# Splitting a LayerNorm's normalize steps over ScalarE, GpSimd and VectorE in an eight-core backbone step

## The chip, the cores and the metric

The program runs on all 8 cores of one Trainium2 chip. Every core runs the same instructions on its own data, with no exchange between cores. The metric is the device time in microseconds of the slowest core; lower is better. Engine names are those of the profile: PE is TensorE's matmul, PEld its weight load, DVE is VectorE, ACT is ScalarE, POOL is GpSimd, SP is SyncE, which here only issues DMAs.

## What is computed

One inference step of a two-layer diffusion backbone, run by each core for two groups of 1024 tokens of 1024 features, first the context group P and then the sample group S. Layer 0 joins a state-space path and differential attention; layer 1 mixes tokens by Fourier transforms. Around both layers stand the two LayerNorm forms that the change touches:

```python
def _ln(x):
    mu = jnp.mean(x, -1, keepdims=True)
    var = jnp.mean(jnp.square(x - mu), -1, keepdims=True)
    return (x - mu) * lax.rsqrt(var + LN_EPS)

def _modulate_input(x, cond, w_mod_l, b_mod_l):
    m = jax.nn.silu(cond) @ w_mod_l + b_mod_l
    shift, scale, gate = jnp.split(m[:, None, :], 3, axis=-1)
    return _ln(x) * (1.0 + scale) + shift, gate

def _post_norm(x, gate, out, ln_g_l, ln_b_l):
    return _ln(ALPHA * x + gate * out) * ln_g_l + ln_b_l
```

## The kernel before

The kernel is a list of instructions. `A(engine, emit, r, w)` appends one, and a tracker turns the keys that it reads (`r`) and writes (`w`) into semaphore waits. Each engine then runs its own instructions strictly in the order of that list, so an instruction that waits holds back everything behind it on its engine. DMAs are issued in the same lists: those of `"sp"` on SyncE, those of `"pool"` on GpSimd. Nothing reorders the list.

The 1024 tokens of a group are eight tiles of 128 tokens, each 128x1024 in float32. A LayerNorm of a tile is one chain: `ln_stats` (L478) takes two `bn_stats` and a `bn_aggr` on DVE, a square root on ACT and a reciprocal on DVE; then three DVE instructions over the whole tile subtract the mean and multiply by the reciprocal root, multiply by a row vector, and add a row vector. `ln_mod_T` (L486) does this for a layer's input, writes the bf16 tile `hb`, has PE transpose it (L498) and ACT copy it into `hT` (L500), from which all matmuls of the layer read. `post_norm` (L502) does it for a layer's output and writes the float32 tile `ost`.

These chains run in three stages for each group, with all 64 LayerNorms of the program in them (32 of each form):
- the opening stage of layer 0, in `run_group`: load a tile `xt`, `ln_mod_T`, eight times;
- the stage between the layers, in `out_proj_postnorm` with `sink0`: load `xt`, add it (L909), `post_norm`, store, `ln_mod_T` of the result, eight times;
- the closing stage, `out_proj_postnorm` with `sink1`: load `xt`, add it, `post_norm`, store, eight times.

Ahead of the first and second stage, `mod_vectors` (L456) computes the row vectors `mrep` (shift, 1+scale, gate): it loads the condition `cc`, makes `screp` of it, and for twelve slices loads 1 MB of weights `wmod`, does eight matmuls (L471) and adds a slice of the bias `brep` (L473), one buffer that SP reloads every second slice (L468). All weights come through `wload` (L448), which issues the DMA from POOL into one of six buffers `wr0` to `wr5`:

```python
        i = self.nxt("wr", 6)
        ...
        self.A("pool", lambda e: e.dma_start(out=view, in_=srcv), w=[f"wr{i}"], dk=f"wr{i}")
```

So POOL can issue a load for a later stage as soon as a buffer is free, provided that nothing ahead of it in POOL's list waits. Besides these loads POOL had one kind of work: a copy of the state in the scan of the state-space path (L622), which ACT does for the other half of the partitions (L621).

Of the kernel before, what the change touches and what calls it, by code (L numbers as in the profile page):

```python
# [7 lines left out]
F32 = mybir.dt.float32  # L8
BF16 = mybir.dt.bfloat16
ALU = mybir.AluOpType  # L10
AF = mybir.ActivationFunctionType
# [5 lines left out]
LN_EPS = 1e-5  # L17
# [126 lines left out]
def phase0(nc, dr, sems):  # L144
    tr = Tracker(sems)
    es = contextlib.ExitStack()
    with es:
# [6 lines left out]

        def A(eng, fn, r=(), w=(), dk=None):
            return tr.add(eng, fn, reads=r, writes=w, dma_key=dk)
# [42 lines left out]

        A("sp", lambda e: e.dma_start(out=identf[:], in_=dr["ident"]), w=["identf"], dk="identf")  # L200
        A("sp", lambda e: e.dma_start(out=maskF[:], in_=dr["maskF"]), w=["maskF"], dk="maskF")
        A("sp", lambda e: e.dma_start(out=maskB[:], in_=dr["maskB"]), w=["maskB"], dk="maskB")
        A("dve", lambda e: e.tensor_copy(out=identb[:], in_=identf[:]), r=["identf"], w=["identb"])
        for i, (src, dst, dn) in enumerate([("lam_re", LR, "LR"), ("lam_im", LI, "LI")]):
            A("sp", lambda e, i=i, src=src: e.dma_start(out=lin[i][:], in_=dr[src].rearrange("d g p -> g d p")),
              w=[f"lin{i}"], dk=f"lin{i}")
# [154 lines left out]
class Main:  # L361
# [10 lines left out]
    def A(self, eng, fn, r=(), w=(), dk=None):  # L372
        return self.tr.add(eng, fn, reads=r, writes=w, dma_key=dk)
# [6 lines left out]
    def alloc(self, es):  # L380
        nc = self.nc

        def sb(name, shape, dt):
            return es.enter_context(nc.sbuf_tensor("m_" + name, shape, dt))

        def ps(name, shape, dt):
            return es.enter_context(nc.psum_tensor("m_" + name, shape, dt))
        self.hT = sb("hT", [128, 8, 1024], BF16)
        self.AB = sb("AB", [128, 16384], BF16)
        self.C = sb("C", [128, 16384], BF16)  # L390
        self.T = sb("T", [128, 16384], BF16)
        self.wr = [sb(f"wr{i}", [128, 2048], BF16) for i in range(6)]
        self.mrep = sb("mrep", [128, 3072], F32)
        self.brep = sb("brep", [128, 512], F32)
        self.lngr = sb("lngr", [128, 1024], F32)
        self.lnbr = sb("lnbr", [128, 1024], F32)
        self.xt = [sb(f"xt{i}", [128, 1024], F32) for i in range(2)]
        self.xn = sb("xn", [128, 1024], F32)
        self.hb = [sb(f"hb{i}", [128, 1024], BF16) for i in range(2)]
        self.tmp = [sb(f"tmp{i}", [128, 512], F32) for i in range(4)]  # L400
        self.ost = [sb(f"ost{i}", [128, 1024], F32) for i in range(2)]
        self.stats = sb("stats", [128, 2, 6], F32)
        self.mv = sb("mv", [128, 2], F32)
        self.rstd = sb("rstd", [128, 1], F32)
        self.identf = sb("identf", [128, 128], F32)
        self.identb = sb("identb", [128, 128], BF16)
        self.onesb = sb("onesb", [128, 128], BF16)
        self.onesf = sb("onesf", [128, 128], F32)
        self.pswf = sb("pswf", [128, 128], F32)
        self.pswb = sb("pswb", [128, 128], BF16)  # L410
        self.A8 = sb("A8", [128, 2, 64], F32)
        self.nlam = sb("nlam", [128, 1], F32)
        self.subg = sb("subg", [128, 1], F32)
        self.bglu = sb("bglu", [128, 8], F32)
        self.bfno = sb("bfno", [128, 16], F32)
        self.cc = sb("cc", [128, 8], F32)
        self.sc = sb("sc", [128, 8], F32)
        self.screp = sb("screp", [128, 8, 128], BF16)
        self.st = sb("st", [128, 2, 32, 4], F32)
        self.zz = sb("zz", [128, 2, 32, 4], F32)  # L420
        self.q1 = sb("q1", [128, 2, 32, 4], F32)
        self.q2 = sb("q2", [128, 2, 32, 4], F32)
        self.a8r = sb("a8r", [128, 2, 32, 4], F32)
        self.a8i = sb("a8i", [128, 2, 32, 4], F32)
        self.epsc = sb("epsc", [128, 1], F32)
        self.fin = sb("fin", [128, 2, 4, 64], F32)
        self.pf = [ps(f"pf{i}", [128, 512], F32) for i in range(6)]
        self.pt = [ps(f"pt{i}", [128, 8, 128], BF16) for i in range(2)]
# [48 lines left out]

    def ln_stats(self, src, skey):  # L478
        A = self.A
        for c in range(2):  # L480
            A("dve", lambda e, c=c: e.bn_stats(out=self.stats[:, c, :], in_=src[:, c * 512:(c + 1) * 512]), r=[skey], w=["stats"])  # L481
        A("dve", lambda e: e.bn_aggr(out=self.mv[:], in_=self.stats[:]), r=["stats"], w=["mv"])  # L482
        A("act", lambda e: e.activation(out=self.rstd[:], in_=self.mv[:, 1:2], func=AF.Sqrt, bias=LN_EPS, scale=1.0), r=["mv"], w=["rstd"])  # L483
        A("dve", lambda e: e.reciprocal(out=self.rstd[:], in_=self.rstd[:]), r=["rstd"], w=["rstd"])

    def ln_mod_T(self, src, skey, tt):  # L486
        A = self.A
        self.ln_stats(src, skey)
        b = self.nxt("hb", 2)
        hb = self.hb[b]  # L490
        A("dve", lambda e: e.tensor_scalar(out=self.xn[:], in0=src[:], scalar1=self.mv[:, 0:1], scalar2=self.rstd[:, 0:1],
                                           op0=ALU.subtract, op1=ALU.mult), r=[skey, "mv", "rstd"], w=["xn"])
        A("dve", lambda e: e.tensor_tensor(out=self.xn[:], in0=self.xn[:], in1=self.mrep[:, 1024:2048], op=ALU.mult), r=["xn", "mrep"], w=["xn"])
        A("dve", lambda e: e.tensor_tensor(out=hb[:], in0=self.xn[:], in1=self.mrep[:, 0:1024], op=ALU.add), r=["xn", "mrep"], w=[f"hb{b}"])  # L494
        pi = self.nxt("pt", 2)
        pt = self.pt[pi]
        for kt in range(8):
            A("pe", lambda e, kt=kt: e.transpose(pt[:, kt, :], hb[:, kt * 128:(kt + 1) * 128], self.identb[:]),  # L498
              r=[f"hb{b}", "identb"], w=[f"pt{pi}"])
        A("act", lambda e: e.activation(out=self.hT[:, :, tt * 128:(tt + 1) * 128], in_=pt[:], func=AF.Copy), r=[f"pt{pi}"], w=["hT"])  # L500

    def post_norm(self, zt, zkey, dst, dkey):  # L502
        A = self.A
        self.ln_stats(zt, zkey)
        A("dve", lambda e: e.tensor_scalar(out=self.xn[:], in0=zt, scalar1=self.mv[:, 0:1], scalar2=self.rstd[:, 0:1],
                                           op0=ALU.subtract, op1=ALU.mult), r=[zkey, "mv", "rstd"], w=["xn"])
        A("dve", lambda e: e.tensor_tensor(out=self.xn[:], in0=self.xn[:], in1=self.lngr[:], op=ALU.mult), r=["xn", "lngr"], w=["xn"])
        A("dve", lambda e: e.tensor_tensor(out=dst, in0=self.xn[:], in1=self.lnbr[:], op=ALU.add), r=["xn", "lnbr"], w=[dkey])

    def fence(self, reads, writes):  # L510
        if not hasattr(self, "_dummy"):
# [689 lines left out]
```

How the kernel before makes its waits and increments, by code:

```python
    def emit_engine(self, eng, e):  # L85
        waited = {}
        for (oe, emit, deps, token) in self.ops:
            if oe != eng:
                continue
            need = {}
            for (sid, val, sem, inc, deng) in deps:
                if deng == "pe" and eng == "pe":
                    continue
                if sid not in need or need[sid][0] < val:
                    need[sid] = (val, sem)
            for sid, (val, sem) in need.items():
                if waited.get(sid, 0) >= val:
                    continue
                e.wait_ge(sem, val)
                waited[sid] = val
            emit(e).then_inc(token[2], token[3])
# [9 lines left out]
    def final_waits(self, e, tokens):  # L111
        need = {}
        for (sid, val, sem, inc, deng) in tokens:
            if sid not in need or need[sid][0] < val:
                need[sid] = (val, sem)
        for sid, (val, sem) in need.items():
            e.wait_ge(sem, val)
```

## Time and profile before

| | us |
|---|---|
| three runs, median (lowest to highest) | 4239.37 (4237.51 to 4242.22) |
| the profiled execution's own time | 4243.98 |
| span of that execution on the slowest core (core 6) | 4242.4 |
| spans of all cores | 4209.6 to 4242.4 |
| busy in that span: PE | 2015.1 (47%) |
| DVE | 1489.0 (35%) |
| ACT | 1288.4 (30%) |
| POOL | 511.6 (12%) |

The span reaches from the first to the last instruction of the slowest core; the execution's own time holds 1.6 us more. No engine is busy throughout: the program is a succession of stages, and each has its own limit. So a share of the span says little about a change, and the stages with the LayerNorms have to be read by themselves.

### The profile page before, as it was taken

How to read it: one execution, taken by the hardware profiler on the slowest of the kernel's cores; microseconds unless marked ns; L12 is line 12 of the kernel's file. 1: busy time of each engine (PE TensorE's matmuls, PEld its weight loads, DVE VectorE, ACT ScalarE, POOL GpSimd, SP SyncE). 2: the span in 40 equal slices, each digit the busy share in tenths (PEclk: the TensorE clock that was granted, in tenths of full speed). 3: DMA queues.
4: the chain of work that ended last, by engine and by line, in shares of the span. 5: the costliest groups of instructions: out<-in, count | busy, mean ns of one | idle time of the engine just before them, and what ended most of it. 6: DMA issues, size and time to landing. Idle time of an engine off the chain costs nothing.

```text
span 4242.4 us, 44984 instructions; the slowest of 8 cores (4209.6 to 4242.4 us)
## 1 busy us (share of the span) xinstructions
PE 2015.1 (47%) x13926; PEld 1138.4 (27%) x13926; DVE 1489.0 (35%) x3032; ACT 1288.4 (30%) x2113; POOL 511.6 (12%) x612
## 2 busy tenths in 40 slices
PE   0032410565666418896140020167777670288990
PEld 0021310233335303345130010123333260033470
DVE  2962366222222351113345636422322228010114
ACT  2010456653442003210024353455565501022100
POOL 0000135100000000120002303210000010100110
PEclk9955655776667759998565555589998885699995
DMA  2048100532234543486611020242113262511862
GB/s 25 0 116 123 34 28 23 65 38 38 40 45 48 92 93 35 40 80 88 107 59 21 1 50 1 40 48 23 20 19 33 20 88 90 76 18 11 75 63 74
DMA packets 468603, 210.83 MB, mean 50 GB/s; under 512 B 343184, under 2 KB 443280, under 8 KB 468112
## 3 DMA queue, kind: packets, MB, share of 16 engines
q0 software_dynamic: 343808, 110.38, 25.2%
q1 hardware_dynamic: 116336, 97.04, 8.4%
q8 instruction: 116, 1.90, 0.2%
q10 hardware_dynamic: 8224, 0.52, 0.1%
q14 instruction: 119, 0.97, 0.1%
HBM read 282.29 MB, written 35.98 MB: 75 GB/s over the span
## 4 chain that ended last, share of the span: by engine, by line
PE 39%; DVE 22%; DMA 10%; issue 9%; ACT 9%; DVEq 1%; POOL 1%; SPq 0%; ACTq 0%; POOLq 0%
PE m_pf L896 6%; PE m_pf L988 5%; PE m_pf L755 4%; PE m_pf L968 3%; DMA m_brep<-bmod 3%; PE m_pf L944 3%; PE m_pf L993 3%; PE m_pf L857 3%; DVE m_q L626 2%; DVE m_zz L631 2%; DVE m_st L628 2%; PE m_pf L859 2%; PE m_pf L845 2%; DVE m_stats L481 2%; DVE m_q L627 2%
## 5 line engine op out<-in xcount | busy, mean ns | idle before, releaser
L622 POOL CAST m_T<-m_st 64x64 bf16<-64x64 f32 (+1 forms) x320 | 248.9, 778 | 713.9 <-DVE m_st L628 331.9
L621 ACT ACTIVATE m_T<-m_st 64x64 bf16<-64x64 f32 (+1 forms) x320 | 209.9, 656 | 333.3 <-DVE m_st L628 314.3
L653 PE MATMUL m_pf<-m_T 128*128 128x128 bf16 x256 | 41.6, 308 | 525.2 <-POOL m_T L622 525.2
L896 PE MATMUL m_pf<-m_wr,m_C 128*128 128x128 bf16 x4096 | 233.7, 221 | 9.6 <-DVE m_dummy L513 9.6
L896 PEld LDWEIGHTS m_pf<-m_wr,m_C 128*128 128x128 bf16 x4096 | 233.1, 99 | 12.8 <-issue 12.8
L988 PE MATMUL m_pf<-m_AB,m_wr 128*128 128x512 bf16 x1024 | 231.4, 379 | 1.7 <-ACT m_AB L972 1.7
L855 ACT ACTIVATE m_AB<-m_pf 128x512 bf16<-128x512 f32 (+1 forms) x448 | 219.6, 534 | 19.9 <-PE m_pf L845 11.3
L857 PE MATMUL m_pf<-m_AB 128*128 128x512 bf16 (+1 forms) x448 | 172.3, 385 | 112.2 <-ACT m_AB L855 93.9
L755 PE MATMUL m_pf<-m_hT,m_wr 128*128 128x512 bf16 x768 | 200.5, 420 | 27.3 <-DMA m_wr<-win_e 19.6
L954 DVE CAST m_T<-m_pf 128x512 bf16<-128x512 f32 x64 | 44.2, 691 | 441.1 <-PE m_pf L951 416.3
L471 PE MATMUL m_pf<-m_wr,m_screp 128*128 128x256 bf16 x384 | 72.9, 371 | 237.7 <-DVE m_screp L461 147.5
L498 PE MATMUL m_pt<-m_identb,m_hb 128*128 128x128 bf16 x256 | 32.4, 306 | 318.8 <-DVE m_hb L494 283.2
L864 DVE TENSOR_TENSOR m_tmp<-m_pf,m_tmp 128x256 f32<-128x256 f32 (+1 forms) x96 | 49.3, 513 | 369.3 <-ACT m_tmp L863 369.3
L453 POOL DMA_DIRECT2D m_wr<-win_e x88 | 77.6, 887 | 815.4 <-PE m_pf L755 603.2
L859 PE MATMUL m_pf<-m_AB,m_onesb 128*128 128x512 bf16 (+1 forms) x448 | 175.0, 391 | 0.0
L653 PEld LDWEIGHTS m_pf<-m_T 128*128 128x128 bf16 x256 | 31.8, 146 | 525.9 <-issue 525.9
L944 PE MATMUL m_pf<-m_hT,m_wr 128*128 128x512 bf16 x512 | 118.3, 391 | 107.8 <-DMA m_wr<-win_o 106.7
L845 PE MATMUL m_pf<-m_AB 128*128 128x512 bf16 (+1 forms) x448 | 153.7, 402 | 23.2 <-DVE m_ost L810 13.4
L968 PE MATMUL m_pf<-m_C,m_T 128*128 128x512 bf16 (+1 forms) x768 | 147.1, 343 | 20.5 <-ACT m_T L956 16.7
L997 DVE SCALAR_TENSOR_TENSOR m_C<-m_pf,m_bfno,m_tmp 128x512 bf16<-128x512 f32 x64 | 48.1, 751 | 288.2 <-PE m_pf L988 196.9
L483 ACT ACT_TABLE_LOAD x6 | 7.7, 1283 | 450.4 <-DVE m_mv L482 450.4
L872 PE MATMUL m_pf<-m_tmp,m_onesf 128*128 128x256 f32 (+1 forms) x96 | 67.3, 803 | 157.4 <-DVE m_tmp L869 157.4
(248 smaller groups left out, 4031.5 us busy)
## 6 DMA issues: line engine op xcount, KB each, us to landing
m_wr<-wmod POOLq DMA_DIRECT2D x48, 512.0 KB, 11.4
m_wr<-win_e POOLq DMA_DIRECT2D x80, 256.0 KB, 5.6
m_wr<-wfno POOLq DMA_DIRECT2D x32, 512.0 KB, 6.6
m_xt<-xp SPq DMA_DIRECT2D x16, 512.0 KB, 5.1
m_T<-s_opW SPq DMA_DIRECT2D x32, 256.0 KB, 2.7
m_T<-s_opQ SPq DMA_DIRECT2D x32, 256.0 KB, 2.7
m_wr<-wout_e POOLq DMA_DIRECT2D x16, 512.0 KB, 8.0
x1s<-m_ost SPq DMA_DIRECT2D x16, 512.0 KB, 3.2
```

Of the source, the lines that this page charges most:

```text
L621: A("act", lambda e, cf=cf: e.activation(out=Sb[0:64, :, :, cf], in_=self.st[0:64, :, :, 0:ns], func=AF.Copy), r=["st"], w=["Sb0"])
L622: A("pool", lambda e, cb_=cb_: e.tensor_copy(out=Sb[64:128, :, :, cb_], in_=self.st[64:128, :, :, 0:ns]), r=["st"], w=["Sb1"])
L755: A("pe", lambda e, p=p, kt=kt, wv=wv, ts=ts: e.matmul(p[:], lhsT=wv[:, kt, :], rhs=self.hT[:, kt, ts], start=(kt == 0), stop=(kt == 7)), ...
L845: A("pe", lambda e, p2=p2, kbase=kbase, m=m: e.matmul(p2[:, 0:nq], lhsT=kT[:, kbase:kbase + 128], rhs=qTm[m][:, qs], start=True, stop=True ...
L855: A("act", lambda e, p2=p2, pti=pti, nq=nq: e.activation(out=PT[pti][:, 0:nq], in_=p2[:, 0:nq], func=AF.Exp, scale=0.125), r=[f"pf{pj}"], ...
L857: A("pe", lambda e, vt=vt, pti=pti, nq=nq, kb=kb: e.matmul(po[:, 0:nq], lhsT=vh[:, vt, :], rhs=PT[pti][:, 0:nq], start=(kb == 0), stop=(kb ...
L859: A("pe", lambda e, pti=pti, nq=nq, kb=kb: e.matmul(pz[:, 0:nq], lhsT=self.onesb[:], rhs=PT[pti][:, 0:nq], start=(kb == 0), stop=(kb == nk ...
L896: A("pe", lambda e, p=p, t4=t4, tt=tt, kt=kt, wv=wv: e.matmul(p[:, t4 * 128:(t4 + 1) * 128], lhsT=yT[:, kt, tt * 128:(tt + 1) * 128], rhs= ...
L944: A("pe", lambda e, p=p, kt=kt, kt2=kt2, ts=ts, wv=wv: e.matmul(p[:], lhsT=wv[:, kt, kt2 * 128:(kt2 + 1) * 128], rhs=self.hT[:, kt, ts], s ...
L968: A("pe", lambda e, p=p, tt=tt, tl=tl, f2=f2, co=co, tab=tab, ks=ks, nk1=nk1, n=n: e.matmul(p[:, 0:nk1], lhsT=ucs[:, tt, co + f2 * 128:co ...
L988: A("pe", lambda e, p=p, kt=kt, wf=wf, ts=ts: e.matmul(p[:], lhsT=wf[:, kt, :], rhs=mixedT[:, kt, ts], start=(kt == 0), stop=(kt == 15)), ...
L993: A("pe", lambda e, p2=p2, kt=kt, wz=wz, ts=ts: e.matmul(p2[:], lhsT=wz[:, kt, :], rhs=self.hT[:, kt, ts], start=(kt == 0), stop=(kt == 7) ...
```

## The change

Scratch tiles that were single become pairs, used in turn: `xn`, `stats`, `mv`, `rstd`. A new DVE instruction computes `nmr`, minus mean times reciprocal root, 128x1. The subtract-and-multiply moves from DVE to ACT as an `Identity` activation with `scale=rstd` and `bias=nmr`. The multiplication by the row vector moves from DVE to POOL. The addition stays on DVE.

```diff
-        self.xn = sb("xn", [128, 1024], F32)
+        self.xn = [sb(f"xn{i}", [128, 1024], F32) for i in range(2)]
...
-        self.stats = sb("stats", [128, 2, 6], F32)
-        self.mv = sb("mv", [128, 2], F32)
-        self.rstd = sb("rstd", [128, 1], F32)
+        self.stats = [sb(f"stats{i}", [128, 2, 6], F32) for i in range(2)]
+        self.mv = [sb(f"mv{i}", [128, 2], F32) for i in range(2)]
+        self.rstd = [sb(f"rstd{i}", [128, 1], F32) for i in range(2)]
+        self.nmr = [sb(f"nmr{i}", [128, 1], F32) for i in range(2)]
...
     def ln_stats(self, src, skey):
         A = self.A
+        b = self.nxt("lnb", 2)
+        stats, mv, rstd, nmr = self.stats[b], self.mv[b], self.rstd[b], self.nmr[b]
+        k = f"ln{b}"
...
+        A("dve", lambda e: e.reciprocal(out=rstd[:], in_=rstd[:]), r=[k + "r"], w=[k + "r"])
+        A("dve", lambda e: e.tensor_scalar(out=nmr[:], in0=mv[:, 0:1], scalar1=-1.0, scalar2=rstd[:, 0:1], op0=ALU.mult, op1=ALU.mult),
+          r=[k + "m", k + "r"], w=[k + "n"])
+        return rstd, nmr, [k + "r", k + "n"]
 
     def ln_mod_T(self, src, skey, tt):
         A = self.A
-        self.ln_stats(src, skey)
+        rstd, nmr, lk = self.ln_stats(src, skey)
         b = self.nxt("hb", 2)
         hb = self.hb[b]
-        A("dve", lambda e: e.tensor_scalar(out=self.xn[:], in0=src[:], scalar1=self.mv[:, 0:1], scalar2=self.rstd[:, 0:1],
-                                           op0=ALU.subtract, op1=ALU.mult), r=[skey, "mv", "rstd"], w=["xn"])
-        A("dve", lambda e: e.tensor_tensor(out=self.xn[:], in0=self.xn[:], in1=self.mrep[:, 1024:2048], op=ALU.mult), r=["xn", "mrep"], w=["xn"])
-        A("dve", lambda e: e.tensor_tensor(out=hb[:], in0=self.xn[:], in1=self.mrep[:, 0:1024], op=ALU.add), r=["xn", "mrep"], w=[f"hb{b}"])
+        xb = self.nxt("xn", 2)
+        xn = self.xn[xb]
+        A("act", lambda e: e.activation(out=xn[:], in_=src[:], func=AF.Identity, bias=nmr[:, 0:1], scale=rstd[:, 0:1]), r=[skey] + lk, w=[f"xn{xb}"])
+        A("pool", lambda e: e.tensor_tensor(out=xn[:], in0=xn[:], in1=self.mrep[:, 1024:2048], op=ALU.mult), r=[f"xn{xb}", "mrep"], w=[f"xn{xb}"])
+        A("dve", lambda e: e.tensor_tensor(out=hb[:], in0=xn[:], in1=self.mrep[:, 0:1024], op=ALU.add), r=[f"xn{xb}", "mrep"], w=[f"hb{b}"])
```

`post_norm` is changed in the same three lines, with `lngr` and `lnbr` in the place of the two parts of `mrep`, and with `dst` in the place of `hb`.

How the change stands in the engines' lists is seen at two places. The first is DVE's list in the closing stage, one tile and the start of the next; before, it read:

```order
L909 SCALAR_TENSOR_TENSOR m_AB<-m_xt,m_AB 128x1024
L481 BN_STATS m_stats<-m_AB 128x6 x2
L482 BN_AGGR m_mv<-m_stats 128x2
L484 RECIPROCAL m_rstd<-m_rstd 128x1
L505 TENSOR_SCALAR m_xn<-m_AB,m_mv,m_rstd 128x1024
L507 TENSOR_TENSOR m_xn<-m_xn,m_lngr 128x1024
L508 TENSOR_TENSOR m_ost<-m_xn,m_lnbr 128x1024
L909 SCALAR_TENSOR_TENSOR m_AB<-m_xt,m_AB 128x1024
```

The same place of DVE's list after the change:

```order
L918 SCALAR_TENSOR_TENSOR m_AB<-m_xt,m_AB 128x1024
L485 BN_STATS m_stats<-m_AB 128x6 x2
L486 BN_AGGR m_mv<-m_stats 128x2
L488 RECIPROCAL m_rstd<-m_rstd 128x1
L489 TENSOR_SCALAR m_nmr<-m_mv,m_rstd 128x1
L517 TENSOR_TENSOR m_ost<-m_xn,m_lnbr 128x1024
L918 SCALAR_TENSOR_TENSOR m_AB<-m_xt,m_AB 128x1024
```

Two instructions over the tile have left DVE and a small one has come; the tile's addition (L508, now L517) still stands ahead of everything of the next tile.

The second place is POOL's list from the last weights of group P to the scan of group S (`wout_o` are the weights ahead of the closing stage of P, `wmod` those of `mod_vectors` of S, `win_e` those of the first matmuls behind the opening stage of S). Before:

```order
L453 DMA m_wr<-wfno 128x16x128
L453 DMA m_wr<-win_o 128x8x128
L453 DMA m_wr<-wout_o 128x16x128 x8
L453 DMA m_wr<-wmod 128x8x256 x12
L453 DMA m_wr<-win_e 128x8x256 x4
L622 CAST m_T<-m_st 64x64 x256
```

After:

```order
L454 DMA m_wr<-wfno 128x16x128
L454 DMA m_wr<-win_o 128x8x128
L454 DMA m_wr<-wout_o 128x16x128 x8
L516 TENSOR_TENSOR m_xn<-m_xn,m_lngr 128x1024 x8
L454 DMA m_wr<-wmod 128x8x256 x12
L501 TENSOR_TENSOR m_xn<-m_xn,m_mrep 128x1024 x8
L454 DMA m_wr<-win_e 128x8x256 x4
L631 CAST m_T<-m_st 64x64 x256
```

The eight multiplications of a stage now stand ahead of the loads for the stage behind it. In the opening stage of P they stand in the same way between its `wmod` and its `win_e`. In the stage between the layers they stand behind the `wmod` loads and ahead of the tables of the Fourier path, which already waited for a DVE instruction (a fence, L513) that is listed behind that stage.

## Rows read from the trace of the kernel before

**Rows 1.** Windows of group P's three LayerNorm stages: busy us by engine, granted clock, DMA.

```profile
392.00:443.40 51.40, 7.08 (x56) 5.42 (x56) 39.52 (x57) 9.29 (x16) 0.00 (x0) 0.50 0.20 65
...
1449.00:1557.20 108.20, 7.08 (x56) 5.42 (x56) 89.75 (x122) 11.69 (x24) 0.00 (x0) 0.50 0.26 76
...
1975.00:2070.40 95.40, 0.43 (x8) 0.25 (x5) 50.70 (x65) 2.91 (x9) 0.87 (x1) 0.53 0.27 83
```

**Rows 2.** Timeline, one tile of S's closing stage: start, us, engine, [idle before].

```profile
4161.38 0.16 DVE L484 RECIPROCAL m_rstd<-m_rstd 128x1 f32<-128x1 f32 x1 [0.40 <-ACT m_rstd L483]
4161.65 0.81 DVE L505 TENSOR_SCALAR m_xn<-m_AB,m_mv,m_rstd 128x1024 f32<-128x1024 f32 x1
4162.56 1.23 DVE L507 TENSOR_TENSOR m_xn<-m_xn,m_lngr 128x1024 f32<-128x1024 f32 x1
4163.96 1.23 DVE L508 TENSOR_TENSOR m_ost<-m_xn,m_lnbr 128x1024 f32<-128x1024 f32 x1 [0.17 <-DVE m_xn L507]
4165.32 0.34 SPq L1047 DMA_DIRECT2D ys<-m_ost  x1
4165.76 0.38 SPq L908 DMA_DIRECT2D m_xt<-x1s  x1
4170.10 1.23 DVE L909 SCALAR_TENSOR_TENSOR m_AB<-m_xt,m_AB 128x1024 f32<-128x1024 f32 x1 [4.92 <-DMA m_xt<-x1s]
```

**Rows 3.** Timeline, P's opening stage: one tile's last addition, the next tile's statistics.

```profile
404.24 1.23 DVE L494 TENSOR_TENSOR m_hb<-m_xn,m_mrep 128x1024 bf16<-128x1024 f32 x1
405.38 1.49 DVE L481 BATCH_NORM_STATS2 m_stats<-m_xt 128x6 f32<-128x512 f32 x2
```

**Rows 4.** Groups by line and shape: ACT and POOL; busy us, mean ns | idle before.

```profile
L863 ACT ACTIVATE m_tmp<-m_tmp 128x256 f32<-128x256 f32 x64 | 26.6, 416 | 6.2 <-ACT m_tmp L862 0.4
L863 ACT ACTIVATE m_tmp<-m_tmp 128x512 f32<-128x512 f32 x32 | 20.1, 629 | 2.9
L862 ACT ACTIVATE m_tmp<-m_pf 128x512 f32<-128x512 f32 x32 | 19.1, 597 | 35.8 <-PE m_pf L859 34.4 <-PE m_pf L845 1.4
L874 ACT ACTIVATE m_tmp<-m_pf,m_epsc 128x512 f32<-128x512 f32 x16 | 11.0, 687 | 72.5 <-PE m_pf L872 72.5
L621 ACT ACTIVATE m_T<-m_st 64x256 bf16<-64x256 f32 x64 | 85.0, 1328 | 75.0 <-DVE m_st L628 75.0
L622 POOL CAST m_T<-m_st 64x256 bf16<-64x256 f32 x64 | 108.6, 1696 | 263.3 <-DVE m_st L605 108.8 <-DVE m_st L628 107.7 <-PE m_pf L582 46.8
```

**Rows 5.** Timeline of the scan in P: handovers between DVE and POOL.

```profile
541.13 0.42 DVE L628 TENSOR_TENSOR m_st<-m_q 128x256 f32<-128x256 f32 x1 [0.24 <-POOL m_T L622]
...
541.69 1.74 POOL L622 CAST m_T<-m_st 64x256 bf16<-64x256 f32 x1 [0.79 <-DVE m_st L628]
...
543.67 0.42 DVE L628 TENSOR_TENSOR m_st<-m_q 128x256 f32<-128x256 f32 x1 [0.25 <-POOL m_T L622]
```

**Rows 6.** Timeline around P's last opening tile: its addition, and PE's first matmul.

```profile
442.22 1.23 DVE L494 TENSOR_TENSOR m_hb<-m_xn,m_mrep 128x1024 bf16<-128x1024 f32 x1 [0.53 <-DVE m_xn L493]
...
446.03 14.19 PE L549 MATMUL m_pf<-m_wr,m_hT 128*128 128x256 bf16 x102 [1.43 <-ACT m_hT L500]
```

**Rows 7.** Timeline: loads of win_o behind the Fourier tables, and PE's first use.

```profile
1572.93 5.28 POOL L453 DMA_DIRECT2D m_wr<-win_o  x6
...
1585.63 9.92 PE L944 MATMUL m_pf<-m_hT,m_wr 128*128 128x512 bf16 x32 [27.24 <-DMA m_wr<-win_o]
```

**Rows 8.** Timeline, P's closing stage to S's mod_vectors: last addition, first matmul, POOL.

```profile
2069.09 1.23 DVE L508 TENSOR_TENSOR m_ost<-m_xn,m_lnbr 128x1024 f32<-128x1024 f32 x1 [0.17 <-DVE m_xn L507]
...
2077.42 6.35 PE L471 MATMUL m_pf<-m_wr,m_screp 128*128 128x256 bf16 x32 [101.99 <-DVE m_screp L461]
...
2079.89 0.87 POOL L453 DMA_DIRECT2D m_wr<-wmod  x1 [102.98 <-PE m_pf L471]
```

**Rows 9.** Chain that ended last: bias loads, P's layer 0 (two), then layer 1.

```profile
355.83 8.89 DMA m_brep<-bmod
365.98 12.33 DMA m_brep<-bmod
...
1438.50 3.60 DMA m_brep<-bmod
1443.27 4.14 DMA m_brep<-bmod
```

**Rows 10.** Groups by line and shape: table loads and root on ACT, P and S.

```profile
L483 ACT ACT_TABLE_LOAD x6 | 7.7, 1283 | 450.4 <-DVE m_mv L482 450.4
L483 ACT ACTIVATE m_rstd<-m_mv 128x1 f32<-128x1 f32 x64 | 12.9, 201 | 274.6 <-DVE m_mv L482 274.5
```

More of the change, by code:

```diff
@@ L479, in ln_stats @@
         A = self.A
+        b = self.nxt("lnb", 2)
+        stats, mv, rstd, nmr = self.stats[b], self.mv[b], self.rstd[b], self.nmr[b]
+        k = f"ln{b}"
         for c in range(2):
-            A("dve", lambda e, c=c: e.bn_stats(out=self.stats[:, c, :], in_=src[:, c * 512:(c + 1) * 512]), r=[skey], w=["stats"])
-        A("dve", lambda e: e.bn_aggr(out=self.mv[:], in_=self.stats[:]), r=["stats"], w=["mv"])
-        A("act", lambda e: e.activation(out=self.rstd[:], in_=self.mv[:, 1:2], func=AF.Sqrt, bias=LN_EPS, scale=1.0), r=["mv"], w=["rstd"])
@@ L484, in ln_stats @@
-        A("dve", lambda e: e.reciprocal(out=self.rstd[:], in_=self.rstd[:]), r=["rstd"], w=["rstd"])
+            A("dve", lambda e, c=c: e.bn_stats(out=stats[:, c, :], in_=src[:, c * 512:(c + 1) * 512]), r=[skey], w=[k + "s"])
+        A("dve", lambda e: e.bn_aggr(out=mv[:], in_=stats[:]), r=[k + "s"], w=[k + "m"])
+        A("act", lambda e: e.activation(out=rstd[:], in_=mv[:, 1:2], func=AF.Sqrt, bias=LN_EPS, scale=1.0), r=[k + "m"], w=[k + "r"])
+        A("dve", lambda e: e.reciprocal(out=rstd[:], in_=rstd[:]), r=[k + "r"], w=[k + "r"])
@@ L503, in post_norm @@
         A = self.A
[L504 to L508, printed above, removed]
+        rstd, nmr, lk = self.ln_stats(zt, zkey)
+        xb = self.nxt("xn", 2)
+        xn = self.xn[xb]
+        A("act", lambda e: e.activation(out=xn[:], in_=zt, func=AF.Identity, bias=nmr[:, 0:1], scale=rstd[:, 0:1]), r=[zkey] + lk, w=[f"xn{xb}"])
+        A("pool", lambda e: e.tensor_tensor(out=xn[:], in0=xn[:], in1=self.lngr[:], op=ALU.mult), r=[f"xn{xb}", "lngr"], w=[f"xn{xb}"])
+        A("dve", lambda e: e.tensor_tensor(out=dst, in0=xn[:], in1=self.lnbr[:], op=ALU.add), r=[f"xn{xb}", "lnbr"], w=[dkey])
     def fence(self, reads, writes):
```

## The prediction, made before the changed kernel was run

> **What bounds the kernel now.** I first read the page for the shares, then the busy time by stage for the stages that hold the 64 LayerNorms, then the order of instructions inside one tile. In group P these stages are three windows of 51.4, 108.2 and 95.4 us [rows 1], 255 us together; the three of group S are alike, so about 510 us of the 4242 us span are at stake. The reader is to see how little else happens in them: PE is busy 7 us of 51, ACT 9 us, POOL nothing, and DVE 77% of the first window, 83% of the second and 53% of the third. So there is no other engine's work behind which a longer LayerNorm could hide, and idle engines to which work could go.
>
> One tile of the closing stage shows why DVE is only half busy there [rows 2]. The reciprocal ends at 4161.54, the three passes over the tile follow one another at distances of about 0.1 to 0.2 us, the result is stored, and only behind that store does SP issue the load of the next tile, on which DVE then waits 4.92 us. That is a strictly serial loop, and whatever is added between reciprocal and addition is added to the time. In the opening stage [rows 3] the next tile's statistics start at 405.38, when the addition of 404.24 (1.23 us) has just run out: DVE goes from tile to tile without a pause other than that for the root. The stage between the layers is the two chains one behind the other.
>
> **The change part by part.** The question that decides is whether DVE has something to do while ACT and POOL work on its tile. The order of the lists answers it: the tile's addition still stands ahead of the next tile's statistics, and an engine runs its list in order. So DVE stops at the addition, POOL's product is awaited at once, and no second tile is ever in work. The pairs of scratch tiles are therefore costed at nothing: they remove waits between tiles that a single in-order engine never had (the idle time ahead of the normalize step is a 0.11 us distance, [rows 2]). What the change does is to replace, in one serial chain, two DVE steps by three steps on three engines, with handovers.
>
> What is removed: from the end of the reciprocal (4161.54) to the start of the addition (4163.96) 2.42 us [rows 2].
>
> What takes its place, for one LayerNorm:
> - a distance of 0.11 us and the new `nmr`, a 128x1 DVE instruction like the reciprocal, 0.16 us [rows 2];
> - the handover DVE to ACT. DVE to POOL takes 0.14 us in the scan (541.55 to 541.69, [rows 5]); I take 0.14;
> - the Identity on ACT. 128x256 takes 416 ns and 128x512 takes 629 ns for float32 in SBUF, so 0.832 ns a column, and 1024 columns would take 629 + 512 x 0.832 = 1055 ns. A bias that is a column of its own costs 687 - 597 = 90 ns [rows 4]. No row has a scale that is one; bounds are nothing and another 90. I take 90 for each, as it is the same kind of operand: 1.235 us;
> - the handover ACT to POOL, taken as 0.14;
> - the product on POOL. No row has a POOL instruction with two inputs. The nearest on POOL is the copy of the scan: 1696 ns, where ACT takes 1328 for the mirror image of it on the other partitions, a ratio of 1.277 [rows 4]. Both write that copy scattered, so its own rate (1696 x 4 = 6.78 us for 1024 columns) is the upper bound. The same ratio put to ACT's rate for a contiguous tile gives 1024 x 0.832 x 1.277 = 1.09 us, with ACT's start (416 - 256 x 0.832 = 203 ns) 1.29 us: the lower bound, as if the second input cost nothing. I assume that two inputs are read one after the other: 0.20 + 2 x 1.09 = 2.38 us. It is nearer to the lower bound because the tile is contiguous, like the ACT rows;
> - the handover POOL to DVE: 543.43 to 543.67, 0.24 us [rows 5].
>
> The product is the one term where a page speaks against this change. DVE does it in 1.23 us [rows 2], and the trace has no POOL row for it. The Trainium skill's page "GPSIMD Engine Reference", section "Performance versus the Vector engine", calls GpSimd the wrong choice for ordinary elementwise work and gives 4497 ns for a float32 add of two inputs over 2048 columns; half of that is an estimate of 2.25 us for this tile, and the whole sum would be 8 us lower by it. No run so far shows which of the two holds.
>
> The chain becomes 0.11 + 0.16 + 0.14 + 1.235 + 0.14 + 2.38 + 0.24 = 4.41 us instead of 2.42, and 64 x 1.99 = **127 us** are added. All 64 lie on the path by [rows 1 to 3]. The square root still meets the copy into `hT` on ACT in the opening stage as before, since both follow the addition.
>
> **POOL's list.** The products also stand ahead of weight loads that POOL used to issue during the LayerNorms.
> - Opening stages: the four `win_e` loads now follow the eighth product. From that product to PE's first matmul there are 0.24 + (446.03 - 442.22) = 4.05 us without a wait for weights [rows 6]. A load of this shape that was issued with others behind it let PE start 1585.63 - 1572.93 = 12.70 us later [rows 7]. So 8.65 us are exposed, 17.3 in both groups. Bounds: nothing, if a single load lands in 4 us, and 8.65.
> - `mod_vectors` of S: before, six `wmod` loads had been issued long before, as POOL had been idle for 103 us when the seventh came [rows 8]. Now the first follows the last product, and 0.24 + (2077.42 - 2069.09) = 8.57 us cover it; 12.70 - 8.57 = 4.1 us are exposed. It is PE that is late next, and with it the first bias load.
> - In return, `mod_vectors` of P no longer shares the DMA engines with `win_e`. Its last two bias loads, on which DVE waits, took 8.89 and 12.33 us; those of layer 1, with no load behind them, 3.60 and 4.14 [rows 9]. At most 13.5 us come back. I count the last one only, 8.2 us, since `wmod` loads still run beside the other. In S nothing comes back, as its `wmod` loads themselves come later.
> - Between the layers nothing changes: the tables already waited for a DVE fence listed behind that stage. After the closing stage of S no loads follow.
>
> Together 17.3 + 4.1 - 8.2 = 13 us.
>
> The sum is 127 + 13 = 140 us. The span of 4242.4 becomes 4382, the profiled execution of 4243.98 becomes 4384; the median of the runs is 4.6 us below that execution, so **4380 us**.
>
> **The rivals.**
> *DVE's work as the bound (faster).* If DVE were the limit and found other work during ACT's and POOL's steps, each LayerNorm would lose the 2.42 us and gain 0.27 of `nmr`: 64 x 2.15 = 138 us less, 4102 us. The 77 and 83% busy time of [rows 1] speaks for it. It needs instructions of another tile between `nmr` and the addition on DVE, at least 4.1 us of them; DVE's list has none. From the other side, POOL's product would have to take under 2.38 - 1.99 = 0.39 us for no change.
>
> *Table loads on ACT (slower still).* If Identity did not belong to the table that the root has loaded, every LayerNorm would reload twice: 64 x 2 x 1.283 = 164 us, some 4544 us; one of the two hidden behind the statistics, 4462. Against it: the root ran 64 times with 6 table loads [rows 10], although a plain copy into `hT` stands between the roots of 32 of them. The Trainium skill's page "ScalarE: Activation LUTs", section "Table sets: the hidden batching unit", says that identity and copy are in every set; for the copy the trace agrees, for Identity no run shows it yet.
>
> *POOL at its copy's rate (slower still).* At 6.78 us for the product the sum is 64 x 4.40 = 282 us higher, 4660 us. For it: it is the only POOL row; against it: ACT needs 1328 ns for the same copy, but only 416 for 256 contiguous columns.
>
> **How the numbers follow.** The forecast, the serial chain with a product between 1.29 and 3.6 us, has 0.85; a product slower than that 0.06; table loads 0.05; faster 0.03; no change 0.01. 0.2% (8 us) is about what a measurement of this kernel can tell from no change. The low end is the product's lower bound, 64 x 1.09 = 70 us below the forecast, 4310, less a few microseconds for weights that land in time: 4305. The high end is a product half as slow again as taken, 3.57 us: 64 x 1.19 = 76, 4456, rounded to 4455; beyond it lie the slower rivals. So slower 0.96, same 0.01, faster 0.03.
>
> **What would show it.** Right: DVE idle ahead of both additions, about 4 us each, ended by POOL; the closing stage's tile at some 14.2 us instead of 12.2; DVE's busy time down by 64 x (0.81 + 1.23 - 0.16) = 120 us while the span grows; POOL busy some 150 us more; PE waiting for `win_e` at its first matmuls in both groups. Wrong: statistics of the next tile running before the addition, more than a few table loads ahead of Identity, a product near 1.3 or above 3.6 us, or POOL and DVE overlapping at all in these stages.

## The result, and the profile after

The changed kernel takes 4360.9 us, median of 10 runs; the kernel before took 4244.3 us, median of 10 runs beside them. The ratio is 1.0284, 95% interval 1.0269 to 1.0300: slower by about 120 us. 4380 us had been forecast, in a range of 4305 to 4455. Executions in which one die ran at a lower clock are left out of all ratios and of the single times told below, so a ratio is not always that of the medians told beside it.

The head of the page after, span and busy time, shows DVE relieved and everything else as it was or busier:

```profile
span 4359.3 us, 45268 instructions; the slowest of 8 cores (4334.1 to 4359.3 us)
...
PE 2015.9 (46%) x13926; PEld 1137.0 (26%) x13926; DVE 1372.4 (31%) x2968; ACT 1367.5 (31%) x2177; POOL 662.2 (15%) x676
```

DVE has lost 116.6 us of busy time, ACT has gained 79.1 and POOL 150.6, and the span is 116.9 us longer. The windows of group P's three LayerNorm stages, after, answer to [rows 1]; the columns are the same:

```profile
382.30:449.50 67.20, 7.08 (x56) 5.42 (x56) 24.94 (x49) 19.20 (x24) 20.07 (x10) 0.50 0.16 49
1457.50:1597.80 140.30, 7.08 (x56) 5.42 (x56) 60.58 (x106) 31.52 (x40) 37.40 (x16) 0.50 0.20 66
2012.60:2124.60 112.00, 0.00 (x0) 0.00 (x0) 35.53 (x57) 12.82 (x17) 20.12 (x10) 0.52 0.20 66
```

The stages grew by 15.8, 32.1 and 16.6 us (the third window of before begins 1.4 us ahead of its first sum, that of after 0.2). DVE was 77, 83 and 53% busy in them and is now 37, 43 and 32% busy; no other engine has become busy enough to be the limit. The work of the three engines does not lie side by side: in the whole trace no POOL product overlaps a DVE instruction. One tile of group S's closing stage in the timeline after, which answers to [rows 2], shows why:

```profile
4278.65 0.16 DVE L488 RECIPROCAL m_rstd<-m_rstd 128x1 f32<-128x1 f32 x1 [0.45 <-ACT m_rstd L487]
4278.92 0.21 DVE L489 TENSOR_SCALAR m_nmr<-m_mv,m_rstd 128x1 f32<-128x1 f32 x1
4279.28 1.24 ACT L515 ACTIVATE m_xn<-m_AB,m_nmr,m_rstd 128x1024 f32<-128x1024 f32 x1 [0.74 <-DVE m_nmr L489]
4280.66 2.34 POOL L516 TENSOR_TENSOR m_xn<-m_xn,m_lngr 128x1024 f32<-128x1024 f32 x1 [11.84 <-ACT m_xn L515]
4283.11 1.23 DVE L517 TENSOR_TENSOR m_ost<-m_xn,m_lnbr 128x1024 f32<-128x1024 f32 x1 [3.97 <-POOL m_xn L516]
4284.41 0.34 SPq L1056 DMA_DIRECT2D ys<-m_ost  x1
4284.85 0.38 SPq L917 DMA_DIRECT2D m_xt<-x1s  x1
```

Each start lies just behind the end of the row above it. From the end of the reciprocal to the start of the addition 4.30 us pass, where it was 2.42. DVE stands still for 3.97 us of them, and its idle time is ended by POOL. The groups by line and shape, after, show that all 64 LayerNorms are like this one (busy us, mean ns | idle before and what ended it):

```profile
L515 ACT ACTIVATE m_xn<-m_AB,m_nmr,m_rstd 128x1024 f32<-128x1024 f32 x32 | 39.6, 1239 | 23.1 <-DVE m_nmr L489 23.1
L487 ACT ACT_TABLE_LOAD x6 | 7.7, 1283 | 428.5 <-DVE m_mv L486 428.5
L501 POOL TENSOR_TENSOR m_xn<-m_xn,m_mrep 128x1024 f32<-128x1024 f32 x32 | 74.8, 2337 | 239.4 <-ACT m_xn L500 239.4
L516 POOL TENSOR_TENSOR m_xn<-m_xn,m_lngr 128x1024 f32<-128x1024 f32 x32 | 74.8, 2337 | 420.4 <-ACT m_xn L515 420.4
L502 DVE TENSOR_TENSOR m_hb<-m_xn,m_mrep 128x1024 bf16<-128x1024 f32 x32 | 39.2, 1225 | 128.2 <-POOL m_xn L501 128.2
L517 DVE TENSOR_TENSOR m_ost<-m_xn,m_lnbr 128x1024 f32<-128x1024 f32 x32 | 39.2, 1225 | 128.8 <-POOL m_xn L516 128.8
L489 DVE TENSOR_SCALAR m_nmr<-m_mv,m_rstd 128x1 f32<-128x1 f32 x64 | 13.7, 214 | 6.8
```

DVE waits 128.2 + 128.8 = 257 us for POOL in 64 additions, 4.0 us each. The loads on the chain that ended last, after, show what became of the traffic around these stages:

```profile
358.96 6.61 DMA m_brep<-bmod
366.81 3.50 DMA m_brep<-bmod
448.07 9.80 DMA m_wr<-win_e
...
2125.14 12.63 DMA m_cc<-csmp
...
2250.60 8.19 DMA m_wr<-win_e
```

The two bias loads answer to [rows 9], where they took 8.89 and 12.33 us. The two waits for `win_e` are new.

### The profile page after: what moved, and what is told of

Read it like the earlier page. It is cut to its first block, busy times and chain, and to the rows that moved or that the text cites. A ratio compares the mean times of both kernels' runs of the same rounds, so it can differ in the third digit from the quotient of the medians.

```text
span 4359.3 us, 45268 instructions; the slowest of 8 cores (4334.1 to 4359.3 us)
## 1 busy us (share of the span) xinstructions
PE 2015.9 (46%) x13926; PEld 1137.0 (26%) x13926; DVE 1372.4 (31%) x2968; ACT 1367.5 (31%) x2177; POOL 662.2 (15%) x676
## 4 chain that ended last, share of the span: by engine, by line
PE 38%; DVE 19%; ACT 11%; DMA 10%; issue 10%; POOL 4%; DVEq 1%; ACTq 0%; SPq 0%; POOLq 0%
PE m_pf L905 5%; PE m_pf L997 5%; PE m_pf L764 4%; PE m_pf L977 3%; PE m_pf L953 3%; DMA m_brep<-bmod 3%; PE m_pf L1002 3%; PE m_pf L866 3%; DVE m_q L635 2%; DVE m_zz L640 2%; DVE m_st L637 2%; PE m_pf L868 2%; POOL m_xn L516 2%; PE m_pf L854 2%; POOL m_xn L501 2%
## 5 line engine op out<-in xcount | busy, mean ns | idle before, releaser
L662 PEld LDWEIGHTS m_pf<-m_T 128*128 128x128 bf16 x256 | 31.6, 145 | 526.6 <-issue 526.6
L854 PE MATMUL m_pf<-m_AB 128*128 128x512 bf16 (+1 forms) x448 | 153.0, 401 | 24.1 <-DVE m_ost L819 13.6
```

Source lines behind the costliest of these rows:

```text
L854: A("pe", lambda e, p2=p2, kbase=kbase, m=m: e.matmul(p2[:, 0:nq], lhsT=kT[:, kbase:kbase + 128], rhs=qTm[m][:, qs], start=True, stop=True ...
```

## The experiments

Theory A is the prediction's: the loss is the longer serial chain, because each addition stands in DVE's list ahead of the next tile's work. Rival C is that the weight loads held back in POOL's list make the loss. Rival D came up on the way: that POOL and DVE slow each other down as soon as they work at the same time. The first four runs take the change apart.

**Pairs alone.** All passes stay on DVE; only the pairs of scratch tiles remain of the change. Against the changed kernel:

```diff
-        A("act", lambda e: e.activation(out=xn[:], in_=src[:], func=AF.Identity, bias=nmr[:, 0:1], scale=rstd[:, 0:1]), r=[skey] + lk, w=[f"xn{xb}"])
-        A("pool", lambda e: e.tensor_tensor(out=xn[:], in0=xn[:], in1=self.mrep[:, 1024:2048], op=ALU.mult), r=[f"xn{xb}", "mrep"], w=[f"xn{xb}"])
+        A("dve", lambda e: e.tensor_scalar(out=xn[:], in0=src[:], scalar1=mv[:, 0:1], scalar2=rstd[:, 0:1], op0=ALU.subtract, op1=ALU.mult), r=[skey] + lk, w=[f"xn{xb}"])
+        A("dve", lambda e: e.tensor_tensor(out=xn[:], in0=xn[:], in1=self.mrep[:, 1024:2048], op=ALU.mult), r=[f"xn{xb}", "mrep"], w=[f"xn{xb}"])
```

> Only the pairs of scratch tiles (xn, stats, mv, rstd); all three passes over the tile stay on VectorE, as before the change. Theory A (one serial chain in VectorE's list; pairs remove no wait): 4240 us, within 0.2% of the kernel before. Rival B (the pairs do remove waits between tiles, and the split hides it): more than 0.2% faster, up to 64 x 0.1 = 6 us and more.

Measured against the kernel before: 1.0011 (0.9998 to 1.0024). The pairs bring and cost nothing that can be told.

**ScalarE alone, GpSimd alone.** One run keeps the Identity on ACT and puts the product back on DVE, the other keeps the product on POOL and puts the subtract-and-multiply back on DVE.

```diff
-        A("pool", lambda e: e.tensor_tensor(out=xn[:], in0=xn[:], in1=self.lngr[:], op=ALU.mult), r=[f"xn{xb}", "lngr"], w=[f"xn{xb}"])
+        A("dve", lambda e: e.tensor_tensor(out=xn[:], in0=xn[:], in1=self.lngr[:], op=ALU.mult), r=[f"xn{xb}", "lngr"], w=[f"xn{xb}"])
```

> Normalize on ScalarE as Identity, product back on VectorE. Theory A: from reciprocal to addition 0.11 + 0.21 (nmr) + 0.15 + 1.24 + 0.10 + 1.23 + 0.11 = 3.15 us instead of 2.4, so 64 x 0.75 = 48 us over before, 4288 us. Rival C (the loss is made by GpSimd's list, in which products stand ahead of weight loads, not by the chain): no product is in that list here, so 4240 us, as before.

```diff
-        A("act", lambda e: e.activation(out=xn[:], in_=zt, func=AF.Identity, bias=nmr[:, 0:1], scale=rstd[:, 0:1]), r=[zkey] + lk, w=[f"xn{xb}"])
+        A("dve", lambda e: e.tensor_scalar(out=xn[:], in0=zt, scalar1=mv[:, 0:1], scalar2=rstd[:, 0:1], op0=ALU.subtract, op1=ALU.mult), r=[zkey] + lk, w=[f"xn{xb}"])
```

> Normalize back on VectorE, product on GpSimd. Theory A: 0.11 + 0.81 + 0.14 + 2.34 + 0.10 = 3.50 us instead of 2.4, so 64 x 1.1 = 70 us, less some 7 us that the later weight loads gave back in the changed kernel: 4303 us. Rival C: the whole loss of the change, 4360 us, since all products stand in GpSimd's list.

Measured: 1.0126 (1.0107 to 1.0146) and 1.0167 (1.0151 to 1.0183); at 4244 us that is 53 and 71 us, together 124, about the whole loss. Theory A had expected 48 and 63. The second number is the difference of the two engines on the same product, 64 x (2.337 - 1.225) = 71 us. In the first, the group of the product shows what DVE now waits for:

```profile
L501 DVE TENSOR_TENSOR m_xn<-m_xn,m_mrep 128x1024 f32<-128x1024 f32 x32 | 39.2, 1226 | 46.6 <-ACT m_xn L500 46.6
```

46.6 / 32 = 1.46 us, the Identity with its two handovers, for the 0.81 us that it took away and 0.21 of `nmr` beside it.

**Weight loads ahead of the products.** The changed kernel, with `win_e` and the first six `wmod` loads of S listed ahead of the products of the stage before them; `wload` then hands out the load that is already listed.

```diff
+        elif not self.last_group:
+            for n in range(6):
+                self.early[("wmod", 0, n)] = self.wload(dr["wmod"][0][:, n * 256:(n + 1) * 256], 8, 256)
...
+        for cb in range(4):
+            self.early[("win_e", cb)] = self.wload(dr["win_e"][:, cb * 256:(cb + 1) * 256], 8, 256)
```

> The changed kernel with the four win_e loads listed ahead of the products of the opening stage, and the first six wmod loads of S ahead of those of P's closing stage. Theory A: the matmuls behind the opening stages start some 6 and 4.5 us sooner, the bias loads of P lose their 9.7 us again, the condition's load of S is back from 12.6 to 4 us: within 0.3% of the changed kernel's 4361 us, either way. Rival C: most of the loss is back, under 4300 us.

Measured: 1.0299 (1.0282 to 1.0315), where the changed kernel itself has 1.0284 (1.0269 to 1.0300). The edit does what it should: in its trace PE's first matmuls behind the opening stages wait for ACT's `hT` and no longer for `win_e`. P's last bias load takes 11.65 us again, and nothing comes back in all, so rival C falls.

**The overlapping order.** If the order in DVE's list is the cause, another order should turn the loss into a gain. These kernels list the next tile's front (sum, statistics, root, `nmr`, Identity, product) ahead of the addition of the tile before; a third `xn` tile lies in a part of the tile `T` that is free in these stages. The same order was run with the passes split over three engines, all on DVE, and with the Identity alone on ACT.

```diff
-            self.ln_mod_T(xt, f"xt{b}", tt)
+            st = self.mod_head(xt, f"xt{b}")
+            if tt > 0:
+                self.mod_tail(prev, tt - 1)
+            prev = st
...
+        cur = front(0)
...
+            nx = front(tt + 1) if tt < 7 else None
...
+            self.post_tail(cur, ost[:], f"ost{oi}")
```

`front` is the sum and `ln_head`, which goes as far as the product; `mod_tail` and `post_tail` begin with the addition.

> The change's split over three engines, but listed so that VectorE takes the next tile's statistics (and in the two later stages the next tile's load and sum) ahead of a tile's addition; three xn tiles. Theory A (the loss is the serial list): VectorE's own work per LayerNorm is about 4.1 us with its waits for the root, so the opening tile takes some 4.2 us instead of 8.2 (16 tiles, -64 us against the changed kernel), the stage between the layers 9.6 instead of 17.2 (16 tiles, -120), the closing stage 6 instead of 14.2, because the next load is also issued ahead of the store (16 tiles, -130): about 4050 us, faster than both kernels. Rival D (a GpSimd product blocks VectorE when they overlap): VectorE's passes grow by up to 2.3 us for each product, 64 x 2.3 = 147 us, and the time is near 4200 us.

> The same list order with all three passes on VectorE, as before the change. It says what order alone gives. Theory A: VectorE is the bound with some 6 us for a LayerNorm: the opening tile 5.9 instead of 6.3, the middle 13 instead of 13.2, the closing one 7.4 instead of 12.2: about 4150 us, so the split is worth about 100 us once its steps overlap. Rival D: not slower than the split version in the same order.

> The same list order, normalize on ScalarE, product on VectorE. Theory A: VectorE has 1.33 us more for a LayerNorm than in the split version, 5.4 instead of 4.1, so 64 x 1.33 = 85 us slower than it, about 4135 us. Rival D: as fast as the split version or faster, because nothing on GpSimd overlaps with VectorE.

Measured: 0.9888 (0.9727 to 1.0049), 0.9982 (0.9962 to 1.0001) and 1.0096 (1.0031 to 1.0161). All three missed what was expected, by some 80 to 150 us, and the first came near the 4200 us that rival D had named. A further run puts the order and the early weight loads together:

> The split in the overlapping order, with the weight loads listed ahead of the products. Theory A: within 0.4% of the overlapping split version, either way, since what the matmuls gain behind the opening stages the bias loads lose. Rival C (GpSimd's list costs much): some 20 us faster or more.

Measured: 0.9876 (0.9852 to 0.9899), the first kernel that clearly beats the one before. The early weights are not what did it: its executions took 4184 to 4190 us, those of the overlapping split without them 4174, 4178 and 4226, and the 4226 is what makes that interval wide. The rows show what the expectations had overlooked. In the run with the Identity on ACT, the product stood right behind it in DVE's list; this is the group of 22 of its 32 products with `mrep`:

```profile
L499 DVE TENSOR_TENSOR m_xn<-m_xn,m_mrep 128x1024 f32<-128x1024 f32 x22 | 27.0, 1226 | 32.0 <-ACT m_xn L498 32.0
```

32.0 / 22 = 1.45 us is waited ahead of each: the same stall in another place. And with the passes split, one tile of the closing stage and a sum of the middle stage look like this in the timeline (order and early weights together):

```profile
4117.92 1.23 DVE L926 SCALAR_TENSOR_TENSOR m_AB<-m_xt,m_AB 128x1024 f32<-128x1024 f32 x1 [5.85 <-DMA m_xt<-x1s]
...
4123.30 0.34 SPq L1081 DMA_DIRECT2D ys<-m_ost  x1
...
4123.74 0.38 SPq L925 DMA_DIRECT2D m_xt<-x1s  x1
4128.20 1.23 DVE L926 SCALAR_TENSOR_TENSOR m_AB<-m_xt,m_AB 128x1024 f32<-128x1024 f32 x1 [5.03 <-DMA m_xt<-x1s]
...
1483.15 2.34 POOL L501 TENSOR_TENSOR m_T<-m_T,m_mrep 128x1024 f32<-128x1024 f32 x1 [2.17 <-ACT m_T L500]
1483.47 3.10 DVE L926 SCALAR_TENSOR_TENSOR m_AB<-m_xt,m_AB 128x1024 f32<-128x1024 f32 x1 [1.85 <-DMA m_xt<-xp]
```

The next tile's load still stands behind a store in SP's list, and DVE still waits 5 us for it: with the chain out of the way, the load is the next limit, as it was before the change [rows 2]. And a sum that takes 1.22 us takes 3.10 in the middle stage, beside a POOL product that started 0.32 us ahead of it, which is rival D.

**Loads ahead of the stores.** The last four runs list each `xt` load two tiles ahead of its use. One has the passes split and the weights ahead, one has all passes on DVE, one has the Identity on ACT with the product moved beside the addition. The fourth is the kernel before with these loads alone.

```diff
-        for tt in range(8):
+        def load(tt):
...
+        ld = {0: load(0), 1: load(1)}
...
+            if tt < 6:
+                ld[tt + 2] = load(tt + 2)
```

The product that moves beside the addition, in the run with the Identity on ACT:

```diff
     def mod_tail(self, st, tt):
...
+        xn, xk, row, rkey = st
+        A("dve", lambda e: e.tensor_tensor(out=xn[:], in0=xn[:], in1=row, op=ALU.mult), r=[xk, rkey], w=[xk])
```

> The split over three engines in the overlapping order, with the weight loads listed ahead of the products as in the run before, and now also with the tile loads of the two later stages listed two tiles ahead of their use and ahead of the stores. Theory A (a product on GpSimd is paid only because its own addition is awaited at once; what ate the gain of the overlapping order so far is the tile load that stood behind a store): closing stage about 6.5 us a tile instead of 14.2, stage between the layers about 11 instead of 17.2, opening stage 4.2 as in the runs before; together 290 us less than the changed kernel, some 4080 us. Rival D (GpSimd's products slow down the two-input instructions of VectorE that now run beside them, 1.2 to over 3 us for the sum): near 4190 us, no better than the run with the loads behind the stores, and with the sums still above 3 us.

> The same order and the same early tile loads, with all passes on VectorE. Theory A: opening tile about 6.0 us, between the layers 13 instead of 13.4, closing tile about 7.2 instead of 12.2 since only the load was waited for there: some 4150 us. Rival D, read from the pair: if this kernel is no slower than the one that splits over three engines, then GpSimd's product is worth nothing even when it is overlapped.

> The same order and early tile loads, with the Identity on ScalarE and the product on VectorE, now listed beside the tile's addition, behind the next tile's statistics, so that VectorE need not wait for the Identity. Theory A: VectorE loses 0.81 us a LayerNorm and gains 0.2: opening tile 5.3 us, between the layers 11.9, closing 6.6: some 4115 us, behind the split over three engines. Rival D: ahead of it, as no GpSimd product stands beside VectorE's sums.

> The kernel before, its LayerNorms untouched and in their old order, with only the tile loads of the two later stages listed two tiles ahead of their use. Theory A: the 4.92 us wait for the load goes in the closing stages, 12.2 to about 7.5 us a tile, and nothing changes between the layers: 16 times 4.7 is 75 us, some 4165 us. Rival: the load is hidden there only if the engines that move it are free; if it still lands late behind the stores, no change.

| loads ahead, and | ratio to before (95% interval) | executions, us |
|---|---|---|
| passes split, weights ahead | 0.9651 (0.9624 to 0.9678) | 4096.95, 4108.20 |
| Identity on ACT | 0.9776 (0.9708 to 0.9844) | 4138.28, 4146.82, 4181.68 |
| all passes on DVE | 0.9815 (0.9791 to 0.9838) | 4169.12, 4174.98 |
| nothing else | 0.983 by the means, no interval | 4177.91, 4179.26 |
| the kernel before, same chip | | 4246.30 to 4257.35 |

In the mean of these executions all came out 14 to 41 us above what theory A expected, and in the order that it expected. Rival D had the split near 4190 us and the kernel with the Identity alone ahead of it; neither came. The loads alone give some 74 us without touching a LayerNorm: the tile of the closing stage in that run shows the load issued ahead of its need, and the sum without a wait.

```profile
4136.76 1.23 DVE L508 TENSOR_TENSOR m_ost<-m_xn,m_lnbr 128x1024 f32<-128x1024 f32 x1
4137.90 1.22 DVE L914 SCALAR_TENSOR_TENSOR m_AB<-m_xt,m_AB 128x1024 f32<-128x1024 f32 x1
4138.12 0.34 SPq L1054 DMA_DIRECT2D ys<-m_ost  x1
4139.20 0.32 SPq L908 DMA_DIRECT2D m_xt<-x1s  x1
...
4145.09 1.22 DVE L914 SCALAR_TENSOR_TENSOR m_AB<-m_xt,m_AB 128x1024 f32<-128x1024 f32 x1
```

The tile now takes 7.19 us instead of 12.2. On top of that the overlapping order is worth little while all passes are on DVE (4169 to 4175 against 4178 and 4179): DVE's own instructions make 6.4 of those 7.19 us, so there is hardly a gap that another tile could fill. The split is worth some 70 us more, 4097 and 4108: the same split that cost 120 us in the old order.

The stages show where the gains lie. They are measured in group P, as the median of the eight cores, from the first sum (or statistics) to the end of the last addition. The loads alone leave the opening and the middle stage at 51.6 and 107.8 us (51.4 and 108.0 before) and take the closing stage from 94.2 to 59.5. With the split in the new order the three take 38.6, 87.1 and 58.4; the same without the early tile loads had 38.5, 107.1 and 79.1. So the closing stage owes nearly all to the loads, the opening stage to the order and the split, and the middle stage needs both.

The timeline of the closing stage of that fastest kernel shows three engines at work at once, and rival D's price:

```profile
4068.79 1.23 DVE L932 SCALAR_TENSOR_TENSOR m_AB<-m_xt,m_AB 128x1024 f32<-128x1024 f32 x1 [0.31 <-ACT m_xn L500]
4068.83 3.39 POOL L501 TENSOR_TENSOR m_xn<-m_xn,m_lngr 128x1024 f32<-128x1024 f32 x1 [2.17 <-ACT m_xn L500]
...
4070.47 1.49 DVE L487 BATCH_NORM_STATS2 m_stats<-m_AB 128x6 f32<-128x512 f32 x2 [0.46 <-DVE m_AB L932]
...
4086.03 2.34 POOL L501 TENSOR_TENSOR m_xn<-m_xn,m_lngr 128x1024 f32<-128x1024 f32 x1 [2.12 <-ACT m_xn L500]
4086.06 3.39 DVE L932 SCALAR_TENSOR_TENSOR m_AB<-m_xt,m_AB 128x1024 f32<-128x1024 f32 x1 [0.32 <-ACT m_xn L500]
4089.55 1.49 DVE L487 BATCH_NORM_STATS2 m_stats<-m_AB 128x6 f32<-128x512 f32 x2
```

At 4068.79 DVE's sum starts 0.04 us ahead of POOL's product, takes its usual 1.23 us, and the product takes 3.39 instead of 2.34. At 4086.03 the product starts first by 0.03 us, takes its usual 2.34, and the sum takes 3.39. Whichever starts second ends nearly a full duration of its own behind the first, 2.20 us (POOL) and 1.08 us (DVE): they do not share, one waits. All 32 overlaps of a product with a DVE sum or addition in this trace go the same way. The statistics, which read one tile, run beside the product at 4070.47 at their usual 1.49 us. Over the whole kernel the groups give the price:

```profile
L932 DVE SCALAR_TENSOR_TENSOR m_AB<-m_xt,m_AB 128x1024 f32<-128x1024 f32 x32 | 51.7, 1616 | 10.2 <-ACT m_xn L500 5.4 <-ACT m_T L500 4.5 <-DVE m_AB L914 0.2
L501 POOL TENSOR_TENSOR m_xn<-m_xn,m_lngr 128x1024 f32<-128x1024 f32 x21 | 60.8, 2895 | 83.0 <-ACT m_xn L500 83.0
```

32 x (1.616 - 1.222) = 13 us on DVE. POOL pays too: its 64 products take 2.67 us in the mean instead of 2.34, 21 us in all. Rival D is real, but it takes a small part of what the overlap gives.

## Why the prediction was right

*The order of the lists makes the chain serial: right.* DVE idles 4.0 us ahead of every addition until POOL is done, as was said. The strongest evidence is not the trace after but the pair of opposite results: the split costs 120 us where each addition stands ahead of the next tile, and gains some 70 us over the passes on DVE where it does not and the loads come early. (In that last comparison the split kernel alone has its weights listed ahead; in the pair without the early tile loads they brought nothing.)

*The chain, 1.99 us for each LayerNorm, 127 us: right.* The six stages grew by 15.8, 32.0, 17.8, 15.5, 31.6 and 15.9 us, 128.6 together, measured from the first start to the start of the last addition; the medians of the eight cores add up to 126.9. From the reciprocal to the addition, the stretch that the sum counted, 64 LayerNorms took 277.6 us instead of 154.2: 123.4 us more, 1.93 each, and the other 5 us lie in waits outside that stretch. Inside, the errors nearly cancel. In the mean `nmr` took 0.21 us instead of 0.16, the handovers DVE to ACT 0.16 and ACT to POOL 0.15 instead of 0.14, POOL to DVE 0.14 instead of 0.24, the Identity 1.24 instead of 1.235, the product 2.337 instead of 2.38. The value chosen for the product is right in its size, with some luck, as its bounds were 1.29 and 6.78 us. That two inputs are read one after the other, the reason given for it, is not shown by that.

The Trainium skill's page "GPSIMD Engine Reference", section "Performance versus the Vector engine", led to an estimate of 2.25 us for the product; the trace has 2.337, 0.09 above that estimate and 0.04 below the value taken. Its rule against elementwise work on GpSimd held for the order as it was, and not for the order in which DVE had other work.

*POOL's list, +13 us: this is the step that failed, in its size.* The waits are there, but smaller. From the last addition to PE's first matmul the time grew by 6.0 us in P and 4.5 in S, 10.5 instead of 17.3, since a `win_e` load took 9.80 and 8.19 us from its issue, and not the 12.70 of [rows 7]. That row was one core's: in the same profile the first `win_o` load of P took 5.8 to 13.1 us on the eight cores, and the first `win_e` loads after the change took 5.6 to 10.3. `mod_vectors` of S lost 1.1 us instead of 4.1. The bias loads of P gave back 9.7 us instead of 8.2. So this term comes to +2 on the slowest core, and by the medians of the eight cores to 3.9 + 2.2 + 1.3 - 10.2 = -2.8. The remaining stages, in which nothing was changed, took 13.6 us less on this core than on the core profiled before, 12.3 of it in layer 0 of P and S (3.6 and 8.7), between PE's first matmul behind the opening stage and the first sum of the middle stage. The other cores show that most of this is scatter. In S that stretch took 1297.0 to 1310.0 us on the eight cores before, and the slowest core had the 1310.0; the medians before and after are 1301.8 and 1301.4. In P the medians are 1003.0 and 999.4, the cores before 997.3 to 1005.4, and no run here says whether that difference is an effect of the change. Together 128.6 + 2 - 13.6 = 117 us, the growth of the span.

*No table loads for Identity: right.* They are still 6. The Trainium skill's page "ScalarE: Activation LUTs", section "Table sets: the hidden batching unit", has identity in every set, and the trace now agrees.

*The faster rival, DVE as the bound:* its condition was named rightly, instructions of another tile between `nmr` and the addition. It was not fulfilled in the changed kernel. The fastest kernel fulfils it and comes to those 4102 us, but by another sum, in which some 74 us are the tile loads, so that the two numbers meet by chance: with the loads left where they were, the same order stopped at 0.9876.

*The signs that were named* all came: DVE's busy time down by 116.6 us (120 named), POOL's up by 150.6 (150), a closing tile of 14.2 us (the additions of two tiles in a row start at 4268.93 and 4283.11), PE waiting for `win_e` in both groups, and no work of POOL and DVE side by side in these stages.

## What to carry to other kernels

Before spreading one chain over several engines, read the list of the engine that has the last step: if that step stands ahead of the next tile's first, every handover and every slower engine is paid in full, and pairs of buffers change nothing, as here. First take away the wait that ends last in each stage (here a load listed behind a store, 74 us without any change to the arithmetic), then change the order, and only then spread the work. Two engines that are to run side by side should be timed side by side, since one may stop the other.

## What the runs showed of the hardware

- A DVE sum and a POOL product, both with two inputs in SBUF, exclude each other: 1.23 us and 2.34 us alone, 3.39 us for the one that starts second when both start within 0.04 us. DVE's statistics, with one input, are not held up. The Trainium skill's page "SBUF — State Buffer", section "Who interferes with whom", describes an exclusive port that a DVE instruction with two SBUF inputs and a GpSimd instruction that reads SBUF both need; the trace agrees, and the prediction had no occasion for it, as nothing overlapped.
- The 128x8 condition of S (`cc`) landed 3.90 us after its issue before the change, and 12.63 us after it, amid the six `wmod` loads that POOL issues at that time. On the other cores whose chains show it, it took 3.3 to 5.2 us before and 9.8 to 12.4 after. The timeline after:

```profile
2123.11 5.31 POOL L454 DMA_DIRECT2D m_wr<-wmod  x6
2125.14 0.49 SPq L459 DMA_DIRECT2D m_cc<-csmp  x1
...
2137.84 1.28 ACT L461 ACT_TABLE_LOAD   x1 [17.15 <-DMA m_cc<-csmp]
```

  The bias loads that follow were shorter in return, and `mod_vectors` lost only 1.1 us in all.
- A handover between engines cost 0.14 to 0.16 us in the mean over the 64 LayerNorms of the changed kernel, with single ones from 0.09 to 0.59. In the scan before, POOL to DVE had taken 0.24 us [rows 5].
